# A recurrent layer's 1536 channels in twelve tiles of 128 partitions instead of sixteen of 96

### What is the reference?

```python
def rg_lru(x, w_a, b_a, w_x, b_x, lam, reverse):
    B, S, _ = x.shape
    xb = x.reshape(B, S, N_RNN_BLOCKS, RNN_BLOCK_W)
    r = jax.nn.sigmoid((jnp.einsum("bsni,nij->bsnj", xb, w_a).reshape(B, S, D_RNN) + b_a).astype(jnp.float32))
    i = jax.nn.sigmoid((jnp.einsum("bsni,nij->bsnj", xb, w_x).reshape(B, S, D_RNN) + b_x).astype(jnp.float32))
    log_a = -LRU_C * r * jax.nn.softplus(-lam.astype(jnp.float32))
    a = jnp.exp(log_a)
    mult = jnp.sqrt(-jnp.expm1(2.0 * log_a))
    u = mult * (i * x.astype(jnp.float32))
...
    _, hs = lax.associative_scan(combine, (a, u), axis=1, reverse=reverse)
    return hs

def recurrent_block(h, w_in, conv_w, conv_b, w_a, b_a, w_x, b_x, lam, w_out):
    z = h @ w_in
    xr, gate = jnp.split(z, 2, axis=-1)
    xr = centred_depthwise_conv(xr, conv_w, conv_b)
    y = (rg_lru(xr, w_a[0], b_a[0], w_x[0], b_x[0], lam[0], reverse=False)
         + rg_lru(xr, w_a[1], b_a[1], w_x[1], b_x[1], lam[1], reverse=True))
    y = y.astype(h.dtype) * jax.nn.gelu(gate)
    return y @ w_out
```

### Which lines change?

Channels go in twelve tiles of 128 partitions. An input or gate slot is 256 columns wide (12 slots in place of 16), and an output slot has 256 rows (6 in place of 8). Three tiles hold four gate blocks and form a group, so there are four groups in place of eight steps. A block that straddles two tiles is cut into pieces (`GATE_PARTS`): for each tile there is one full product of 128 rows and 128 columns, whose weights are zero outside the blocks, and the pieces that cross from one tile to another are narrow products of 32 or 64 output partitions. The gate bias is now a bias operand of the tanh; this splits each tanh over two gates in two of 256 columns. The four leading `gt` slots go, the slots have a new order (`RNN_ORDER`), and the filler products (`next_bank_busy`) are 24 in place of 36 and 60. POOL zeroes the gate weights and issues their first two groups ahead of its residual scaling (`scaled(1)`), whose row buffers the new decay and scratch tiles reuse, so that ACT's first gates wait for it (`xs_ready`).

In the hunks of the recurrence the removed lines are left out; they stand in the kernel before, in the functions `recurrence`.

```diff
@@ -32,6 +32,9 @@
 KC = D // P
 NEG = -1e30
 N_SUB = 10
+GATE_PARTS = ((0, 0, 96, 0, 96, 0, 0), (1, 0, 32, 0, 32, 96, 96), (1, 32, 96, 32, 96, 0, 128), (2, 0, 64, 0, 64, 64, 192),
+              (2, 64, 96, 64, 96, 0, 256), (3, 0, 96, 0, 96, 32, 288), (1, 32, 96, 0, 32, 0, 384), (2, 0, 64, 64, 96, 64, 416),
+              (1, 0, 32, 32, 96, 96, 448), (2, 64, 96, 0, 64, 0, 512))
 LN_EPS = 1e-5
 ALPHA = 4.0 ** 0.25
 NRAW = 3
@@ -48,12 +51,14 @@
 WARM_ROWS = 22
 WARM_XT = 7
 WARM_BB = 16
-WARM_OUT = (36, 60)
-GT_FIRST = 4
+WARM_OUT = 24
 HD1 = 128
 NH1 = 8
-RB_N = 16
-RB_W = 96
+RNT = 12
+RING = 9
+RNN_ORDER = (("in", 0), ("in", 1), ("gt", 0), ("in", 2), ("gt", 1), ("in", 3), ("gt", 2), ("in", 4), ("gt", 3), ("in", 5), ("gt", 4),
+             ("out", 0), ("gt", 5), ("out", 1), ("out", 2), ("out", 3), ("out", 4), ("out", 5))
+GATES_AFTER = {("gt", 0): 0, ("gt", 1): 1, ("gt", 3): 2, ("gt", 4): 3}
 FF1 = 4096
 FF2 = 2816
 NB_BUCKETS = 32
...
@@ -210,14 +215,17 @@
         XTF = put("xt", [P, KC, S], at=hid_at + 8 * KB)
 
         a = hid_at
-        XC = put("rnn_conv_out", [RB_W + 1, RB_N, S], at=a)
-        GG = put("rnn_gelu_gate", [RB_W, RB_N, S], at=a + 16 * KB)
-        WG = put("rnn_gate_w", [RB_W + 1, 2, 8, RB_W], at=a + 32 * KB)
-        RQ = put("rnn_gates", [RB_W, 2, 2, 2, 2, S], at=a + 38 * KB)
-        RR, RI = RQ[:, 0], RQ[:, 1]
-        RA = put("rnn_a", [RB_W, 2, 2, 2, S], at=a + 54 * KB)
-        XP = put("rnn_conv_in", [RB_W, 2, 2, 260], at=gbc_at)
-        RTM = put("rnn_tmp", [RB_W, 2, 2, S], at=lv_at)
+        XC = put("rnn_conv_out", [P, RING, S], at=a)
+        GG = put("rnn_gelu_gate", [P, RING, S], at=a + 9 * KB)
+        WG = put("rnn_gate_w", [P, 2, 2, 2, 576], at=a + 18 * KB)
+        RR = [[put("rnn_r00", [P, 3, S], at=a + 36 * KB), put("rnn_r01", [P, 3, S], at=a + 39 * KB)],
+              [put("rnn_r10", [P, 3, S], at=a + 48 * KB), put("rnn_r11", [P, 3, S], at=gbc_at)]]
+        RI = [[put("rnn_i00", [P, 3, S], at=a + 42 * KB), put("rnn_i01", [P, 3, S], at=a + 45 * KB)],
+              [put("rnn_i10", [P, 3, S], at=a + 51 * KB), put("rnn_i11", [P, 3, S], at=a + 54 * KB)]]
+        RA = [[put("rnn_a00", [P, 3, S], at=xn_at), put("rnn_a01", [P, 3, S], at=xn_at + 3 * KB)],
+              [put("rnn_a10", [P, 3, S], at=a + 57 * KB), put("rnn_a11", [P, 3, S], at=a + 60 * KB)]]
+        RTM = put("rnn_tmp", [P, 3, S], at=gbc_at + 3 * KB)
+        XP = put("rnn_conv_in", [P, 2, 2, 260], at=lv_at)
 
         a = hid_at
         CB = put("conv_qkv_t", [P, 24, S], at=a)
...
@@ -262,6 +270,10 @@
         TB = ctx.enter_context(nc.psum_tensor("tiles", [P, NTB, 512], F32))
         Y = ctx.enter_context(nc.psum_tensor("y_rows", [P, NT, D], F32))
 
+        def y_parts(b):
+
+            return ((0, 2), (2, 3)) if b == 2 else ((0, 3),)
+
         def u_group(g):
 
             return UU[:, g // 2, :, g % 2, :]
@@ -329,15 +341,11 @@
                         if i > 0:
                             add_rows((s, "w2", i - 1), I["mlp_w2"][s // 2], 256 * (i - 1), P, 2)
                 elif s == 2:
-                    for i in range(GT_FIRST):
-                        add_cols((s, "gt", i), I["rnn_w_in"][0], 192 * (8 + i), 192)
-                    for i in range(12):
-                        if i < 8:
-                            add_cols((s, "in", i), I["rnn_w_in"][0], 192 * i, 192)
-                        if i < 8 - GT_FIRST:
-                            add_cols((s, "gt", GT_FIRST + i), I["rnn_w_in"][0], 192 * (8 + GT_FIRST + i), 192)
-                        if i >= 4:
-                            add_rows((s, "out", i - 4), I["rnn_w_out"][0], 192 * (i - 4), RB_W, 2)
+                    for name, i in RNN_ORDER:
+                        if name == "out":
+                            add_rows((s, "out", i), I["rnn_w_out"][0], 256 * i, P, 2)
+                        else:
+                            add_cols((s, name, i), I["rnn_w_in"][0], 256 * (i + (6 if name == "gt" else 0)), 256)
                 elif s % 3 != 2:
                     l, f = (s - 4) // 3, (s - 4) % 3 // 2
                     n = FF2 // 256
...
@@ -790,47 +799,45 @@
                         hidden_rows(s, i - 1, n)
 
             def recurrence(s):
...
+                def gates(b):
+
+                    pe.wait_ge(*past(f"rnn_w_in{b % 2}", b))
+                    for t in range(3):
+                        pe.wait_ge(*past("xc_ready", 3 * b + t))
+                    x = [XC[:, (3 * b + t) % RING, :] for t in range(3)]
+                    for d in range(2):
+                        banks = [topen(("gate", b, d, t), "A") for t in range(3)]
+                        w = [WG[:, b % 2, q, d, :] for q in range(2)]
+                        for t in range(3):
+                            for q in range(2):
+                                pe.matmul(banks[t][:, q * S:(q + 1) * S], w[q][:, t * P:(t + 1) * P], x[t], start=q == 0, stop=q == 1)
+                        for q in range(2):
+                            e0 = pe.matmul(banks[0][96:P, q * S:(q + 1) * S], w[q][:, 384:416], x[1], start=False, stop=q == 1, skip_group_check=True)
+                            e2 = pe.matmul(banks[2][0:32, q * S:(q + 1) * S], w[q][:, 416:448], x[1], start=False, stop=q == 1, skip_group_check=True)
+                        e0.then_inc(*inc("tile_done", ("gate", b, d, 0)))
+                        for q in range(2):
+                            pe.matmul(banks[1][0:64, q * S:(q + 1) * S], w[q][:, 448:512], x[0], start=False, stop=q == 1, skip_group_check=True)
+                            e1 = pe.matmul(banks[1][64:P, q * S:(q + 1) * S], w[q][:, 512:576], x[2], start=False, stop=q == 1, skip_group_check=True)
+                        e1.then_inc(*inc("tile_done", ("gate", b, d, 2)))
+
+                def y_pair(i):
+                    return (s, "out", i), lambda k: YH[:, (2 * i + k) % 8, :], lambda k: YL[:, (2 * i + k) % 8, :], 0
+
+                for name, i in RNN_ORDER[:-2]:
+                    if name == "out":
+                        pe.wait_ge(*past("yl", (2 * i + 1) // 3))
+                        if i == 0:
+                            y_wait(s)
+                        rows_slot(*y_pair(i), i == 0)
+                    else:
+                        cols_slot((s, name, i), XH, XL, "A", ready=xready(s) if (name, i) == RNN_ORDER[0] else None)
+                    if (name, i) == RNN_ORDER[0]:
                         gate_rows(s)
...
+                    if (name, i) in GATES_AFTER:
+                        gates(GATES_AFTER[(name, i)])
+                next_bank_busy(WARM_OUT)
+                pe.wait_ge(*past("yl", 3))
+                rows_tail(s, y_pair(4), y_pair(5), lambda: None)
 
             def mixer(s):
                 l = (s - 4) // 3
@@ -1205,56 +1212,97 @@
                 act.wait_ge(*past("bias_out"))
                 def gelu(i):
                     step((s, "gt", i))
...
+                    bank = pair_of(tile((s, "gt", i)))
+                    if 2 * i + 1 >= RING:
+                        act.wait_ge(*past("rnn_v", (2 * i + 1 - RING) // 3))
+                    r = 2 * i % RING
+                    if r + 1 < RING:
+                        evac((s, "gt", i), GG[:, r:r + 2, :], ACT.Gelu_apprx_tanh, bank)
+                    else:
+                        act.activation(GG[:, r, :], bank[:, 0, :], ACT.Gelu_apprx_tanh).then_inc(*inc("gate_r", ("gelu", i)))
+                        evac((s, "gt", i), GG[:, 0, :], ACT.Gelu_apprx_tanh, bank[:, 1, :])
+
+                def conv_in(i):
+                    step((s, "in", i))
+                    bank = tile((s, "in", i))
                     if i == 0:
...
+                        act.wait_ge(*past("xp_zero"))
+                    if i >= 2:
+                        act.wait_ge(*past("xc_ready", 2 * i - 3))
+                    evac((s, "in", i), XP[:, i % 2, :, 2:2 + S], src=pair_of(bank))
+                    act.wait_ge(*past("free_A", (s, "in", i)))
+                    for jj in range(2):
+                        ct = 2 * i + jj
+                        if ct >= RING:
+                            act.wait_ge(*past("rnn_one", ("ix", (ct - RING) // 3, 1)))
+                        act.activation(XC[:, ct % RING, :], XP[:, i % 2, jj, 0:S], ACT.Identity, scale=RC1[:, ct:ct + 1],
+                                       bias=RC1[:, 48 + ct:49 + ct]).then_inc(*inc("rnn_tap0", i))
+
+                def gates(b):
+                    if b == 0:
+                        act.wait_ge(*past("decay_cols"))
+                        act.wait_ge(*past("xs_ready", (s - 1, 1)))
+                    if b >= 2:
+                        act.wait_ge(*past("yl", b - 2))
+                    for d in range(2):
+                        for t in (0, 2, 1):
+                            ch = 12 * d + 3 * b + t
+                            bank = tile(("gate", b, d, 0 if t == 0 else 2))
+                            bank = TB[:, known.get(("tile", ("gate", b, d, t)), 0) % NTB, :]
```

(208 more changed lines are left out.)

97 lines of the change are left out of this document (removed).

### Where does the old version spend its time?

One profiled execution on the slowest core, in us unless ns is written; L12 is line 12 of the kernel. 1 busy time (PEld: TensorE's weight loads), 2 busy tenths in 40 slices (PEclk: granted clock), 3 DMA queues, 4 the chain that ended last, 5 costly groups with the idle time before them and its releaser, 6 DMA issues.

```text
span 2263.8 us, 36177 instructions
## 1 busy us (share of the span) xinstructions
PE 2168.8 (96%) x15272; PEld 1997.2 (88%) x15272; DVE 1559.0 (69%) x1871; ACT 1133.0 (50%) x1500; POOL 352.8 (16%) x306
## 2 busy tenths in 40 slices
PE   4889999999999999999999999999999999999998
PEld 4668998887899899999899899999999988998997
DVE  6888897698755754569865774465456996757545
ACT  2344444796544443456664453344345767445342
POOL 2112324331110210030021140022003001112000
PEclk9899999999999999999999999999999999999999
DMA  9749894444365455665442465546566554235552
GB/s 358 240 143 333 300 329 152 119 115 126 133 215 191 157 198 187 166 190 150 122 118 70 149 205 183 181 149 220 185 182 168 154 136 112 94 124 183 194 189 93
DMA packets 304982, 396.96 MB, mean 175 GB/s; under 512 B 48032, under 2 KB 263706, under 8 KB 304821
## 3 DMA queue, kind: packets, MB, share of 16 engines
q1 hardware_dynamic: 285440, 336.75, 46.5%
q0 software_dynamic: 18496, 57.59, 8.1%
q10 hardware_dynamic: 884, 0.30, 0.1%
HBM read 393.53 MB, written 1.07 MB: 174 GB/s over the span
## 4 chain that ended last, share of the span: by engine, by line
PE 74%; DVE 15%; ACT 5%; issue 3%; DMA 1%; POOL 0%; SPq 0%; DVEq 0%; ACTq 0%; POOLq 0%
PE tiles L522 15%; PE tiles L523 15%; PE tiles L524 15%; PE y_rows L522 7%; PE y_rows L523 7%; PE y_rows L524 7%; DVE weights_lo L1439 4%; PE tiles L935 2%; ACT weights_hi L1053 2%; DVE ada_acc L1487 2%; DMA ada_ring<-in_ada_w_dram 1%; ACT xt L1090 1%; PE tiles L653 1%; PE tiles L629 1%; DVE rnn_gates L1769 1%
## 5 line engine op out<-in xcount | busy, mean ns | idle before, releaser
L1439 DVE TENSOR_TENSOR weights_lo<-weights_raw,weights_hi 128x2048 fp32r<-128x2048 f32 (+2 forms) x316 | 765.5, 2431 | 433.2 <-ACT weights_hi L1053 432.5
L522 PE MATMUL tiles<-xt_hi,weights_hi 128*128 128x256 f32 (+1 forms) x3200 | 911.6, 285 | 16.1 <-ACT xt L1090 7.0
L523 PE MATMUL tiles<-xt_lo,weights_hi 128*128 128x256 f32 (+1 forms) x3200 | 905.8, 283 | 0.0
L524 PE MATMUL tiles<-xt_hi,weights_lo 128*128 128x256 f32 (+1 forms) x3200 | 905.8, 283 | 0.0
L1053 ACT ACTIVATE weights_hi<-weights_raw 128x2048 fp32r<-128x2048 f32 (+2 forms) x316 | 592.3, 1878 | 218.0 <-PE y_rows L524 165.7
L522 PEld LDWEIGHTS tiles<-xt_hi,weights_hi 128*128 128x128 f32 (+1 forms) x3200 | 607.2, 190 | 31.9 <-issue 24.6
L523 PEld LDWEIGHTS tiles<-xt_lo,weights_hi 128*128 128x128 f32 (+1 forms) x3200 | 607.5, 190 | 2.7
L524 PEld LDWEIGHTS tiles<-xt_hi,weights_lo 128*128 128x128 f32 (+1 forms) x3200 | 607.4, 190 | 0.0
L522 PE MATMUL y_rows<-weights_hi,hid_hi 128*128 128x512 f32 x608 | 239.4, 394 | 0.5 <-DVE weights_lo L1439 0.5
L523 PE MATMUL y_rows<-weights_lo,hid_hi 128*128 128x512 f32 x608 | 237.8, 391 | 0.0
L524 PE MATMUL y_rows<-weights_hi,hid_lo 128*128 128x512 f32 x608 | 237.4, 390 | 0.0
(11 more groups left out here) (367 smaller groups left out, 2767.4 us busy)
## 6 DMA issues: line engine op xcount, KB each, us to landing
weights_raw<-in_ffn_w_dram SPq DMA_DIRECT2D x132, 1024.0 KB, 5.0
weights_raw<-in_mlp_w_dram SPq DMA_DIRECT2D x64, 1024.0 KB, 6.1
weights_raw<-in_w_in_dram SPq DMA_DIRECT2D x52, 1024.0 KB, 5.2
ada_ring<-in_ada_w_dram POOLq DMA_DIRECT2D x76, 512.0 KB, 5.3
weights_raw<-in_rnn_w_in_dram SPq DMA_DIRECT2D x16, 768.0 KB, 4.8
weights_raw<-in_w_in_dram SPq DMA_DIRECT2D x32, 256.0 KB, 4.3
weights_raw<-in_w_branch_a_dram SPq DMA_DIRECT2D x32, 256.0 KB, 4.8
weights_raw<-in_w_branch_b_dram SPq DMA_DIRECT2D x8, 1024.0 KB, 5.2
```

The lines of the kernel that those rows point to most:

```text
L522: pe.matmul(o, a, c, start=first, stop=False)
L523: pe.matmul(o, a, d, start=False, stop=False)
L524: return pe.matmul(o, b, c, start=False, stop=last)
L1439: dve.tensor_tensor(slot_view(WLO, m, NSPL), slot_view(RAW, m, NRAW), slot_view(WHI, m, NSPL).bitcast(F32), ALU.subtract).then_inc(*inc("l ...
```

### What were the times without the change?

| | PE busy | DVE busy | ACT busy | POOL busy |
|---|---|---|---|---|
| whole span, 2263.8 us | 2168.8 us (96%) | 1559.0 (69%) | 1133.0 (50%) | 352.8 (16%) |
| 376 to 400 us | 24.00 | 14.65 | 11.46 | 22.96 |
| 420 to 440 us | 19.52 | 15.11 | 19.78 | 9.15 |
| 460 to 480 us | 18.52 | 17.89 | 18.83 | 4.57 |
| 500 to 520 us | 18.95 | 19.52 | 18.49 | 4.57 |
| 540 to 560 us | 14.68 | 16.01 | 11.79 | 0.00 |

### Faster or slower?

Run time went up by 1.2%.

The change makes the kernel slower: 2291.03 us, median of four runs (2289.3 to 2292.6), against 2264.09 us before (2262.86 to 2265.74). The ratio is 1.0119 (1.2% slower), with a 95% interval of 1.0107 to 1.0131.

A forecast was written before the change was run, and what follows sets the result against it. Both the PE's work and the chain behind each group of gates were taken to bound the recurrent sublayer. 21.6 us less work, against about 12 to 14 more waiting, gave -9 us: 2254.5 us, range 2238 to 2270.

The forecast's parts named there:

- The PE's work falls by 21.6 us: Recurrent sublayer: input products -22.8 us, output -11.0, fillers -8.6, gate products +20.8, a narrow one priced like a full one.
- The PE waits some 7 us at the start, because ACT's first gates wait for POOL's scaled rows at 404: Recurrent sublayer's start: POOL's rows ready near 404, not 390; ACT's first gates wait, and the PE some 7 us.
- Banks cost about 3 us in each of four groups, the convolution about 4 in groups 1 to 3: Gate groups: second direction needs banks ACT still reads, about 3 us; convolutions queue behind the larger group, about 4 us.
- Together about 35 us of waits: Recurrent sublayer: start, banks, convolutions and longer last scans together about 35 us, against some 12 before and the fillers.
- Net: -9 us: Whole kernel: 21.6 us less PE work, less about 12 to 14 us more waiting, gives -9 us.
- The strongest way to slower, 5 us more a group and 2272 us: Gate groups: ACT's tanh, exp, root and slot rounding hold each second convolution 5 us longer; 2272 us; chance of slower 0.24.

### Why was the prediction wrong?

It forecast 2254.5 us, 9 us faster, with 2238 to 2270 as its range; the kernel took 2291.03 and is 27 us slower.

The main cause is the order in which the PE and ACT meet each group of gates. The PE came to the gate products before ACT and DVE could deliver their convolution, stood still, and then ran the products at a lower clock. These waits, 19.8 us, were forecast at about that size; what they would do to the clock was not forecast. With the gate products one slot later in the PE's queue, and the convolution's input ahead of the tanhs in ACT's, the kernel took 2267.03 us, 24.0 less. The second cause lies outside the sublayer. With the hidden tiles put back at a multiple of 64 bytes and nothing else changed the kernel took 2280.96 us, 10.1 less. With both it took 2259.63 us, 0.2% or 4.5 us less than the kernel before (ratio 0.9979, 0.997 to 0.9988). So the tiling of 128 partitions pays a little, and the order and the address that came with it cost more.

Against the forecast of -9 us the traces give this sum. The forecast's own numbers make +1.4 and not -9, which is 10.4 more. Cheaper narrow products take 10.5 off. Larger waits add 12.9, products at the lower clock 13.1 and the products outside the sublayer 9.5. That makes +26.4, the difference of the two profiled executions. The steps that failed are thus the size of the waits, the clock, which stood at nothing, the sum itself, and the assumption that nothing outside changes. Only the price of the narrow products erred the other way, and by luck it made the miss smaller.

- **The PE's work falls by 21.6 us.** Too small. The narrow products were priced like full ones, 0.43 us each. They start in pairs, two at the same time, and a direction takes 4.76 us and not 6.0, so eight directions are about 10 us cheaper. At full clock the removed work is 22.8 (input slots) + 11.0 (output slots) + 8.6 (fillers) - 10.3 (gates, 38.1 for 27.8) = 32.1 us. The Trainium skill says in "TensorEngine Tiling (Array Packing)", Key Properties, that tiles of the array work independently and can run loads and matmuls in parallel; by that rule two products of 32 or of 64 output columns in different parts of the array overlap, and the trace agrees (both start at 406.80, the next pair at 407.04).
- **The PE waits some 7 us at the start, because ACT's first gates wait for POOL's scaled rows at 404.** The size was right (6.73) by luck, for the mechanism was not. POOL was done at 400.9, and ACT's first tanh, at 407.97, waited for a gate product. The PE waited for DVE: its convolution of two tiles took 10.77 us beside POOL's products and sums on the rows, and 2.71 when these were left out, which gave 6.8 us back. That gain and the 24.0 of the later gates overlap: with the gates later DVE took 10.93 us and the PE waited only 1.14. The Trainium skill, "SBUF — State Buffer", section "SBUF: two separate sides", calls the port pair that DVE and GpSimd share an exclusive lock, held for a whole instruction; a DVE operation with two SBUF inputs takes part in it against a GpSimd operation that reads SBUF. The convolution's operations have two such inputs and POOL's products and sums read SBUF, and the trace agrees, at up to 2.60 us for an operation that takes 0.48 alone.
- **Banks cost about 3 us in each of four groups, the convolution about 4 in groups 1 to 3.** Right: the banks cost 1.76, 3.73, 1.76 and 4.02 us, 11.3 in all, and the convolution 4.33, 4.43 and 4.33. The convolution's input stood in ACT's queue behind the group before, as forecast.
- **Together about 35 us of waits.** Too small: 46.5 us. The step that was left out is the low parts of the weight slots: 15.4 us in five waits. ACT and DVE split the slots in the same queue as the gates, so a group three tiles long keeps the next slot waiting; one wait is 6.94 us. That ACT and DVE lose a quarter of their columns came true (ACT was busy 26 us less in the sublayer and DVE 28, forecast some 30 each) and did not help, since they were not full but late: DVE was busy 11.31 us of 20 and ACT 5.53 at 480 to 500 us.
- **The clock.** Not in the sum at all. The work fell by 32.1 us and the waits grew by 46.5 - 10.6 = 35.9, which makes +3.8 us; the sublayer grew by 16.9. The 13.1 us between are products at the lower clock, an estimate by difference. Rows bear out its size: where the PE had stood still for 6.73 us before, twelve gate records took 4.85 us at a granted clock of 0.57, and 2.83 at 1.00, and over the eight directions these records alone took 12.0 us more than at 2.83 each. The granted clock of 400 to 560 us was 0.86 in the mean, against 0.97 before. It can't be bought back with fillers: with filler products in the four waits the clock was 0.93 and the first directions ran at 2.83 us again, but the PE then waited up to 6.5 us for banks in the second, and the kernel took 2289.2 us, no clear gain. The waits themselves have to go.
- **Net: -9 us.** The 8.6 us of fillers were taken off twice, once in the 21.6 and once against the waits. With its own numbers the sum was 35 - 12 - 21.6 = +1.4 us.
- **Outside the sublayer nothing changes.** This was not said, only assumed, and it cost about 10 us. Small tiles ahead of the hidden tiles changed their size, and the hidden tiles moved from byte 164224 to 164064. The 512-column products with a hidden tile as stationary operand then step at 0.234 us and not 0.228, in every MLP and FFN sublayer, 1824 products in all (an estimate from these steps: 11 us). The kernel before, with only 32 unused bytes put ahead of these tiles, took 2271.75 us, 7.8 more. Each time the tiles move between a multiple of 64 and 32 bytes beside one, by 160 bytes in one kernel and 32 in the other, and all tiles behind them move too. The two prices (10.1 and 7.8 us) are not told apart by their intervals. Which read makes the products slower was not tested, nor was any place but these.
- **The strongest way to slower, 5 us more a group and 2272 us.** It named the right chain, ACT's tanh, exponentials and slot rounding, and gave it too small a price: it left out the clock (13.1 us) and the low parts of the slots (15.4 us).

What stays open: of the 19.0 us of waits for low parts with the gates one slot later, no run shows whether another place of the slot splits would take them away. The orders of the PE and of ACT were moved together, so no run shows what either gives alone.

### What carries over to other kernels?

Here bigger tiles made each engine's work less and each hand-over longer. When groups grow, ask of each in-order queue what now stands between one group's last producer and its consumer, and put independent work there, before anything is counted as saved. And when a diff changes the size of any buffer, look at the addresses of those behind it and compare the pace of an untouched product in both traces.

### What did the runs show of the hardware?

- 512-column products were slower by 2.7% (0.234 for 0.228 us) when the tiles of their stationary operand began 32 bytes off a multiple of 64, in two kernels; 256-column products with operands at unmoved places kept 0.120 us, as did 256-column filler products on the moved hidden tiles themselves.
- DVE operations with two inputs in SBUF took up to 2.60 us beside POOL's products and sums on 1024 columns, and 0.48 alone.
- Fp32 products of 32 or 64 output columns in different parts of the array ran in pairs, at the price of one (0.22 us from one pair of records to the next).
- Twelve fp32 gate records took 4.85 us (granted clock 0.57) after the PE had stood still for 6.7 us, and 2.83 (granted clock 1.00) after 1.8 us.
